# Expert gate and up products on unsplit float32 weights, with three sets of weight buffers

## The edit

Gate and up weights are no longer split: TensorE multiplies the float32 weights as they were loaded, with the turned rows in float32 as well. The splitting on ScalarE and VectorE is gone, and VectorE instead copies the turned hidden rows. All three matrices of an expert now have three buffers, one transfer per matrix; the norm stage requests the weights of experts 0 and 1. The gathered rows, the hidden rows and the output rows have two buffers each.

```diff
@@ -1411,52 +1411,51 @@
 
     r = {}
     W = KD * DE
-    raw = k.overlay("expert_raw", k.results_at, 3 * W)
-    parts = k.overlay("expert_parts", k.big_at, 4 * W, F32R)
-    second = k.overlay("expert_down", k.big_at + 4 * W, W)
-    rows = k.overlay("expert_rows", k.big_at + 6 * W, 2 * D)
 
     def tiles(ap, at, kk, n):
         return ap[:, at:at + kk * n].rearrange("p (k n) -> p k n", k=kk)
 
-    for i, (nm, kk) in enumerate((("wg", KD), ("wu", KD), ("wd", DE // P))):
-        r[nm] = tiles(raw, i * W, kk, W // kk)
-        if nm != "wd":
-            r[nm + "_hi"], r[nm + "_lo"] = [tiles(parts, (2 * i + j) * W, kk, W // kk) for j in range(2)]
-    r["down"] = [r["wd"], tiles(second, 0, DE // P, 2 * DE)]
-    r["xb"], r["yo"] = rows[:, 0:D], rows[:, D:2 * D]
-    r["hid"] = k.negb[:, 0:DE]
+    homes = (("expert_a", k.results_at), ("expert_b", k.work_at + 9312), ("expert_c", k.big_at))
+    r["slots"] = []
+    for nm, at in homes:
+        raw = k.overlay(nm, at, 3 * W)
+        r["slots"].append({n: tiles(raw, i * W, KD if n != "wd" else DE // P, DE if n != "wd" else 2 * DE)
+                           for i, n in enumerate(KINDS)})
+    for n in KINDS:
+        r[n] = r["slots"][0][n]
+    out = k.overlay("expert_out", k.work_at + 6144, 2 * D + 2 * DE)
+    r["yos"] = [out[:, s * D:(s + 1) * D] for s in range(2)]
+    r["hids"] = [out[:, 2 * D + s * DE:2 * D + (s + 1) * DE] for s in range(2)]
...
+    at = 32 + 2 * NE
+    turned = k.overlay("expert_rows_T", k.misc_at + at, 2 * D)
+    r["xT"] = [tiles(turned, s * D, KD, P) for s in range(2)]
+    rows = k.overlay("expert_rows", k.misc_at + at + 2 * D, 2 * D)
+    r["xbs"] = [rows[:, s * D:(s + 1) * D] for s in range(2)]
+    r["hT"] = tiles(k.overlay("expert_hidden_T", k.misc_at + at + 4 * D, DE), 0, DE // P, P)
+    r["xb"], r["yo"], r["hid"] = r["xbs"][0], r["yos"][0], r["hids"][0]
 
...
-    r["w_in"] = {n: [k.nc.alloc_semaphore(f"{n}{p}_in_{k.n_sems}") for p in range(2)] for n in KINDS[:2]}
-    r["down_in"] = [[k.nc.alloc_semaphore(f"down{s}{p}_in_{k.n_sems}") for p in range(2)] for s in range(2)]
+    r["w_in"] = [{n: k.nc.alloc_semaphore(f"{n}{s}_in_{k.n_sems}") for n in KINDS} for s in range(SLOTS)]
...
-def load_piece(k, layer, r, eng, n, p, e):
+SLOTS = 3
+
+
+def load_weight(k, layer, r, eng, n, e):
 
     src = k.io[{"wg": "moe_w_gate", "wu": "moe_w_up", "wd": "moe_w_down"}[n]]
-    w = (src[layer, bass.ds(e, 1)] if not isinstance(e, int) else src[layer, e:e + 1])
-    half = r[n].shape[1] // 2
-    dst = r["down"][e % 2] if n == "wd" else r[n]
-    landed = r["down_in"][e % 2][p] if n == "wd" else r["w_in"][n][p]
-    eng.dma_start(dst[:, p * half:(p + 1) * half, :],
-                  w.rearrange("a (k p) n -> p (a k) n", p=P)[:, p * half:(p + 1) * half, :]).then_inc(landed, 16)
+    eng.dma_start(r["slots"][e % SLOTS][n], src[layer, e:e + 1].rearrange("a (k p) n -> p (a k) n", p=P))\
+        .then_inc(r["w_in"][e % SLOTS][n], 16)
 
 
 THREE = ((0, 0), (0, 1), (1, 0))
@@ -1500,75 +1499,70 @@
 
 
     nc = k.nc
...
         @block.sync
         def _(sp):
             def load(n, e):
-                for p in range(2):
-                    if n != "wd":
-                        sp.wait_ge(lo_ok[n], 2 * e - 1 + p)
-                    elif e >= 2:
-                        sp.wait_ge(used[n], 2 * e - 3 + p)
-                    load_piece(k, layer, r, sp, n, p, e)
-
-            load("wg", 1)
-            load("wu", 1)
-            load("wd", 1)
+                if e >= SLOTS:
+                    sp.wait_ge(used[n], e - SLOTS + 1)
+                load_weight(k, layer, r, sp, n, e)
+
+            for e in range(2, NE):
+                load("wg", e)
+                load("wu", e)
+                load("wd", e)
+
+        @block.gpsimd
+        def _(pool):
+            def gather(e):
+                if e >= 2:
+                    pool.wait_ge(x_turned, e - 1)
+                gather_rows(k, pool, r["xbs"][e % 2], r["idxs"][:, e, :]).then_inc(x_in[e % 2], 16)
+
+            for xb in r["xbs"]:
+                pool.memset(xb, 0.0).then_inc(cleared, 1)
+            pool.wait_ge(cleared, 2)
+            gather(0)
+            gather(1)
             for e in range(NE):
                 if e + 2 < NE:
-                    load("wg", e + 2)
-                    load("wu", e + 2)
-                    load("wd", e + 2)
-
-        @block.gpsimd
-        def _(pool):
...
+                    gather(e + 2)
+                pool.wait_ge(y_ok, e + 1)
+                scatter_rows(k, pool, T, r["yos"][e % 2], r["idxs"][:, e, :]).then_inc(y_out[e % 2], 16)
+            for s in range(2):
+                pool.wait_ge(y_out[s], 16 * (NE // 2))
...
             def gate_up(n, e):
-                for p in range(2):
-                    pe.wait_ge(lo_ok[n], 2 * e + 1 + p)
-                    for kk in range(p * KD // 2, (p + 1) * KD // 2):
-                        mm = split_products(pe, k.ps[:, 0 if n == "wg" else 1, :], [x[:, kk, :] for x in r["xT"][e % 2]],
-                                            (r[n + "_hi"][:, kk, :], r[n + "_lo"][:, kk, :]), kk == 0, kk == KD - 1)
-                    mm.then_inc(used[n], 1)
+                weights_in(n, e)
+                for kk in range(KD):
+                    mm = pe.matmul(k.ps[:, 0 if n == "wg" else 1, :], r["xT"][e % 2][:, kk, :],
+                                   r["slots"][e % SLOTS][n][:, kk, :], start=(kk == 0), stop=(kk == KD - 1))
+                mm.then_inc(used[n], 1)
 
...
-                for p in range(2):
-                    pe.wait_ge(r["down_in"][e % 2][p], 16 * (e // 2 + 1))
-                    for half in range(2):
-                        c = slice(half * 512, (half + 1) * 512)
-                        for kk in range(p * DE // P // 2, (p + 1) * DE // P // 2):
-                            mm = pe.matmul(k.ps[:, 2 + half, :], r["hT"][:, kk, :], r["down"][e % 2][:, kk, c],
-                                           start=(kk == 0), stop=(kk == DE // P - 1))
-                    mm.then_inc(used["wd"], 1)
+                weights_in("wd", e)
+                for half in range(2):
+                    c = slice(half * 512, (half + 1) * 512)
+                    for kk in range(DE // P):
+                        mm = pe.matmul(k.ps[:, 2 + half, :], r["hT"][:, kk, :], r["slots"][e % SLOTS]["wd"][:, kk, c],
+                                       start=(kk == 0), stop=(kk == DE // P - 1))
+                mm.then_inc(used["wd"], 1)
 
         @block.scalar
         def _(act):
-            def high(n, p, e):
-                act.wait_ge(r["w_in"][n][p], 16 * (e + 1))
-                if e >= 1:
-                    act.wait_ge(used[n], 2 * e - 1 + p)
-                act.activation(piece(r[n + "_hi"], p), piece(r[n], p), ACT.Copy).then_inc(hi_ok[n], 1)
-
-            def high_rows_T(e):
-
+            def copy_rows_T(e):
                 act.wait_ge(x_turned, e + 1)
-                act.activation(r["xT"][e % 2][0], x_ps, ACT.Copy).then_inc(xhi_ok, 1)
+                act.activation(r["xT"][e % 2], x_ps, ACT.Copy).then_inc(xT_ok, 1)
+
+            def silu(e):
+                act.wait_ge(used["wg"], e + 1)
+                if e >= 2:
+                    act.wait_ge(h_turned, e - 1)
+                act.activation(r["hids"][e % 2], k.ps[:, 0, :], ACT.Silu).then_inc(silu_ok, 1)
 
             def copy_y(e):
-                act.wait_ge(used["wd"], 2 * e + 2)
-                if e >= 1:
-                    act.wait_ge(y_out, 16 * e)
-                act.activation(r["yo"], k.ps[:, 2:4, :].rearrange("p a n -> p (a n)"), ACT.Copy).then_inc(y_ok, 1)
-
-            def silu(e):
-                act.wait_ge(used["wg"], 2 * e + 2)
-                if e >= 1:
-                    act.wait_ge(h_turned, e)
-                act.activation(r["hid"], k.ps[:, 0, :], ACT.Silu).then_inc(silu_ok, 1)
-
...
+            copy_rows_T(0)
...
+            copy_rows_T(1)
             for e in range(NE):
-                if e >= 1:
-                    copy_y(e - 1)
-                if e + 2 < NE:
-                    high("wg", 0, e + 2)
-                act.wait_ge(h_turned, e + 1)
-                act.activation(r["hT"], h_ps, ACT.Copy).then_inc(hT_ok, 1)
                 if e + 1 < NE:
                     silu(e + 1)
                 if e + 2 < NE:
-                    high("wg", 1, e + 2)
-                    high("wu", 0, e + 2)
-                    high_rows_T(e + 2)
-                    high("wu", 1, e + 2)
-            copy_y(NE - 1)
+                    copy_rows_T(e + 2)
+                copy_y(e)
 
         @block.vector
         def _(dve):
...
+            for e in range(NE):
                 dve.wait_ge(silu_ok, e + 1)
-                dve.wait_ge(used["wu"], 2 * e + 2)
-                dve.tensor_tensor(r["hid"], r["hid"], k.ps[:, 1, :], ALU.mult).then_inc(hid_ok, 1)
-
-            low("wg", 0, 0)
-            low_rows_T(0)
-            for n, p, e in (("wg", 1, 0), ("wu", 0, 0), ("wu", 1, 0)):
```

(130 more changed lines are left out.)

## The computation

```python
def _moe(xf, router_w, router_bias, w_gate, w_up, w_down):
    ...
    def expert_block(args):
        xblk, e = args
        hid = jax.nn.silu(xblk @ w_gate[e]) * (xblk @ w_up[e])
        return hid @ w_down[e]

    yb = lax.map(expert_block, (xb, blk_e)).reshape(-1, d)
    y_sorted = yb[dest] * wts.reshape(-1)[order][:, None].astype(xf.dtype)
    return jnp.zeros_like(xf).at[tok].add(y_sorted)
```

## Baseline

| | |
|---|---|
| median of 3 runs | 3703.32 us (3686.86 to 3704.09) |
| the profiled execution | 3696.23 us, span 3694.4 us |
| mean granted TensorE clock | 0.864 of full speed |
| TensorE matmul busy (PE) | 3045.5 us, 82% of the span |
| VectorE busy (DVE) | 1706.9 us, 46% |
| ScalarE busy (ACT) | 1334.2 us, 36% |
| split on VectorE, line 1657 | 585.5 us in 256 instructions |
| split on ScalarE, line 1609 | 488.2 us in 256 instructions |
| first to last down product, layer 0 and layer 1 | 1692.4 to about 2336 us, and about 3009 to 3641 us |

### One profiled run, no edit

One profiled execution on the slowest core, in us unless ns is written; L12 is line 12 of the kernel. 1 busy time (PEld: TensorE's weight loads), 2 busy tenths in 40 slices (PEclk: granted clock), 3 DMA queues, 4 the chain that ended last, 5 costly groups with the idle time before them and its releaser, 6 DMA issues. The chain is left out here.

```text
span 3694.4 us, 30418 instructions
## 1 busy us (share of the span) xinstructions
PE 3045.5 (82%) x11814; PEld 2044.6 (55%) x11822; DVE 1706.9 (46%) x2036; ACT 1334.2 (36%) x1697; POOL 242.8 (7%) x184
## 2 busy tenths in 40 slices
PE   7788996689978887649999999385998469999993
PEld 2277673578844444546666666173445446666662
DVE  6742636232145454325555545336554345455553
ACT  5521331211133333105545445222442145454542
POOL 0000002100000000011111111000000011111110
PEclk9988758899987777859999999685999589999997
DMA  8910001022110101318888898310001368888893
GB/s 312 329 48 6 1 1 46 17 80 64 40 37 17 19 15 39 126 37 312 310 325 319 312 327 318 145 46 13 1 1 40 123 239 315 324 317 317 315 326 133
DMA packets 295695, 564.31 MB, mean 153 GB/s; under 512 B 64867, under 2 KB 79563, under 8 KB 295499
## 3 DMA queue, kind: packets, MB, share of 16 engines
q1 hardware_dynamic: 276479, 541.31, 41.4%
q0 software_dynamic: 19072, 21.05, 1.6%
HBM read 566.99 MB, written 41.44 MB: 165 GB/s over the span
## 5 line engine op out<-in xcount | busy, mean ns | idle before, releaser
L1657 DVE TENSOR_TENSOR expert_parts<-expert_raw,expert_parts 128x2048 fp32r<-128x2048 f32 x256 | 585.5, 2289 | 634.0 <-ACT expert_parts L1609 633.5
L1472 PE MATMUL ps<-expert_parts,expert_rows_T 128*128 128x512 f32 x3072 | 758.7, 403 | 62.5 <-issue 56.4
L1609 ACT ACTIVATE expert_parts<-expert_raw 128x2048 fp32r<-128x2048 f32 x256 | 488.2, 1910 | 646.4 <-DMA expert_raw<-in_moe_w_gate_dram 509.9
L1472 PEld LDWEIGHTS ps<-expert_parts,expert_rows_T 128*128 128x128 f32 x3072 | 573.5, 190 | 239.8 <-issue 101.4
L1599 PE MATMUL ps<-expert_down,expert_hidden_T 128*128 128x512 f32 x512 | 225.4, 593 | 2.5 <-ACT expert_rows L1620 2.4
L1599 PE MATMUL ps<-expert_raw,expert_hidden_T 128*128 128x512 f32 x512 | 225.0, 592 | 0.0
L1128 PE MATMUL ps<-xt,work 128*128 128x512 f32 x384 | 215.6, 721 | 1.8 <-ACT xt L1170 1.8
L347 PE MATMUL ps<-const,work 128*128 128x128 f32 x224 | 53.6, 420 | 185.0 <-DVE work L329 158.4
L1116 PE MATMUL ps<-const,misc 128*128 128x128 f32 x832 | 144.7, 315 | 59.9 <-ACT xt L1170 59.3
L1494 POOL DMA_INDIRECT pairs<-expert_rows,misc x64 | 118.8, 1856 | 1119.8 <-ACT expert_rows L1620 1119.8
L1116 PEld LDWEIGHTS ps<-const,misc 128*128 128x128 f32 x832 | 111.8, 163 | 123.0 <-issue 104.7
(11 more groups left out here) (296 smaller groups left out, 4378.6 us busy)
## 6 DMA issues: line engine op xcount, KB each, us to landing
expert_raw<-in_moe_w_gate_dram SPq DMA_DIRECT2D x128, 1024.0 KB, 9.6
expert_raw<-in_moe_w_up_dram SPq DMA_DIRECT2D x128, 1024.0 KB, 14.1
expert_raw<-in_moe_w_down_dram SPq DMA_DIRECT2D x64, 1024.0 KB, 4.8
expert_down<-in_moe_w_down_dram SPq DMA_DIRECT2D x64, 1024.0 KB, 4.8
mod_raw<-in_w_mod_dram SPq DMA_DIRECT2D x48, 1024.0 KB, 5.8
naqkv_raw<-in_ab_w_in_dram SPq DMA_DIRECT2D x24, 512.0 KB, 3.5
work<-pairs SPq DMA_DIRECT2D x20, 512.0 KB, 9.1
work<-mods SPq DMA_DIRECT2D x16, 512.0 KB, 7.0
```

Source lines behind the costliest of these rows:

```text
L1472: mm = pe.matmul(out, stat[a], move[b], start=(first and i == 0), stop=(last and i == 2))
L1609: act.activation(piece(r[n + "_hi"], p), piece(r[n], p), ACT.Copy).then_inc(hi_ok[n], 1)
L1657: dve.tensor_tensor(piece(r[n + "_lo"], p), piece(r[n], p), piece(r[n + "_hi"], p).bitcast(F32), ALU.subtract).then_inc(lo_ok[n], 1)
```

## Timing with the edit

The edit cost 3.0% of the run time.

| | before | after |
|---|---|---|
| median | 3698.62 us (4 runs, 3686.86 to 3704.09) | 3808.78 us (4 runs, 3796.27 to 3812.62) |
| ratio to before, 95% interval | | 1.0296 (1.0260 to 1.0333) |
| span of the profiled execution | 3694.4 us | 3808.0 us |
| TensorE busy | 3045.5 us, 82% | 3195.7 us, 84% |
| VectorE busy | 1706.9 us | 1103.3 us |

The kernel is 110 us slower. VectorE and ScalarE lost 1100 us of work together and TensorE gained 150 us. In the expert stages, where TensorE sets the time, only its own work and its idle time count.

What follows compares the result with a forecast made beforehand. TensorE, about 95% busy, was taken to set the pace in both expert stages. 3703 + 83 (experts) + 31 (norm stages) = 3817 us, with a little less at the stage starts 3808 us; range 3772 to 3842 us.

Steps and rivals of the forecast that it cites:

- The price of the product: Expert stages, TensorE: a float32 gate or up product takes 7.03 us against 5.85 us, together 2.36 us more per expert.
- The mean of single records as a trap: TensorE's gate and up products: mean durations of single records, 403 and 593 ns, overlap and must not be added up.
- The splitting as mostly off the path: Expert stages: splitting on ScalarE and VectorE costs TensorE only its idle time before products, 29.1 us in 29 experts, 1.0 each.
- The sum for the experts: Both expert stages: net +1.3 us for each of 64 experts, +83 us.
- the clock full: TensorE in the expert stages, 1700 to 2300 us: its clock is full, so nothing is to be regained there.
- The stage starts: Start of each expert stage: the first split disappears and buys some time back, taking the sum from 3817 to 3808 us.
- Three buffers add nothing: Expert stages' weight transfers: 6.29 MB in 22 us need 286 GB/s, below the 320 GB/s reached, so three buffers gain nothing.
- The norm stages: Row stores wait behind prefetched weights: another 6.29 MB at about 400 GB/s holds them 15.7 us longer in each, +31 us.
- 83 - 9 = 74 us: Expert stages: +83 us for 64 experts, less what the stage starts buy back (3817 to 3808 us).

## Afterwards

### Why the prediction was right, and where its steps were off

The forecast was 3808 us and slower; measured were 3808.78 us, 110 us over before. The main cause is the float32 product. It costs TensorE more than the three single-pass products that it replaces (7.03 us for a whole gate or up product in place of 5.85 us), in stages in which TensorE already sets the time. With nothing else changed (splitting, buffers and transfers left as they were), float32 gate and up products took the kernel from 3702.6 to 3783.1 us, +80.5 us. The second cause is the place of the deeper prefetch in the queue: with expert 1's weights requested in the router stage and not ahead of the row stores, the changed kernel took 3769.4 us in place of 3807.8 us. The traces put 29.6 us of this in the norm and router stages.

- **The price of the product, right.** The prediction took it from the down product, which was already unsplit and of the same size: 7.03 us against 5.85 us. The changed kernel's gate and up products take 7.03 us each. With three single passes put back on the new buffers, an expert took 2.25 us less in layer 0 and 2.60 us less in layer 1, around the forecast 2 x 1.18 = 2.36 us. By the Trainium skill ("FP8 and Floating Point Precision", TensorE Precision Notes) a true float32 product makes four passes of the array. The traces agree that it costs more than three: 7.03 us for 16 records against 5.7 to 6.0 us for 24 is a ratio of 1.17 to 1.23, below the 4/3 that is estimated by counting the page's four passes against three.
- **The mean of single records as a trap, right.** The page shows 403 ns for a single pass and 592 ns for half a float32 product, so that three of the one (1.21 us) look dearer than two of the other (1.18 us). Records of pipelined matmuls overlap. The length of a whole run of them is what counts.
- **The splitting as mostly off the path, right.** The forecast was that 1100 us less busy time on VectorE and ScalarE returns only TensorE's idle time before its products, 1.0 us per expert. With the splitting left out, three buffers and the short products kept, an expert took 1.29 us less than before in layer 0 and 1.24 us less in layer 1, with whatever the buffers gave in it. With the longer products alone and all splitting left in, that idle time fell from 29.1 to 2.6 us in 600 us.
- **The sum for the experts, some 10% too high.** Predicted were +1.3 us for each of 64 experts, +83 us, before an allowance for the stage starts; the expert stages grew by 75.5 us. Layer 1 came as forecast: 20.53 us per expert became 21.89 us, +1.36 us. Layer 0 had 20.93 us and grew by only 0.96 us, some 12 us less in 30 experts. Of these, 4 us are idle time of TensorE (34.0 us in 30 experts, 1.13 us each and not 1.0), and another 5 us (an estimate) are what three dips of its clock to half speed, of 3.4 us each, had cost the kernel before. The prediction called the clock full from a window in layer 1 and left the dips out. Longer products and no idle time make the same 21.89 us in both layers, whatever the stage had lost before.
- **The stage starts, wrong in sign.** The prediction took 9 us off its sum (3817 to 3808 us), as the first split disappears. The way to the first copied result became 3.0 and 3.9 us longer, for four of the five products on it are longer too. With the three single passes on the new buffers this way was 2.6 and 3.5 us shorter than before: what the prediction expected back was there, and the longer products took more than twice that.
- **"Three buffers add nothing", too strong.** Both with one expert prefetched and with float32 products, the new buffers without splitting took 3768.4 us and the old buffers with splitting 3783.1 us on the same chip. Of these 15 us the traces show about 10 us in the expert stages (656.6 us against 661.9 and 658.3 us for 30 experts, the rest at their ends); another 5 us lie ahead of layer 0's norm, in stages that are the same in both. With the short products the gain was larger (19.3 to 19.6 us per expert on the new buffers, 20.5 to 20.9 us before), but nothing waited for a split there either, and buffers and splitting were not separated.
- **The norm stages, right.** Predicted were 15.7 us in each, from 6.29 MB at 400 GB/s. The wait for the stores grew from 9.49 to 24.18 us and from 9.87 to 24.23 us, and norm and router together by 14.8 and 16.2 us. The Trainium skill ("DMA: Bandwidth & Descriptors", Queues, rings and completion order) says that each DMA engine takes the descriptors of a ring in order. The trace agrees: the store of the first rows, ready at about 1562 us, was requested at 1573.58 us, behind the requests for expert 1's weights, and VectorE went on at 1588.38 us, 14.8 us after that request. In the kernel before, such a store lands 2.6 us after its request in the median of ten.

That 3808 was met to within 1 us is luck. Its 83 - 9 = 74 us for the expert stages met the measured 75.5 us because two misses largely cancelled: layer 0 grew by some 12 us less than forecast, and the two stage starts grew by 6.9 us and did not shrink by 9 us. It also started from 3703 us, where the kernel before took 3698.6 us in its four runs. The two terms measured 75.5 + 31.0 = 106.5 us, and 7.1 us more of the profiled execution lie in stages that nothing changed.

### What to carry to other kernels

Compare forms of a product by the length of a whole run of them in the trace, with the granted clock beside it. Where TensorE is 95% busy, taking work off two other engines gives back little more than its 5% of idle time (here 6% of the time per expert, with the short products kept and the new buffers), and the longer products cost more than that: 2.36 us of 20.7 us, 11%. A prefetch is paid by whatever stands behind it in the queue: put it behind the stores that someone waits for and into a stretch in which the queue is idle, as here the router stage.

### What the runs showed that was not expected

- The transfers of weights had room left: 320 GB/s at a share of 0.89 in the kernel before, and 340 GB/s at 0.93 with shorter products on three sets of buffers.
- A request itself takes longer behind several others: the 2 MB request for expert 1's up weights, the fifth of its size in a row, took 7.50 us to issue in the norm stage, while the second in a row took 0.58 us at the start of the expert stage. The first row store was requested behind all six.
- The stages ahead of the experts took 1551.0 to 1559.2 us in different executions. In the window from 1000 to 1100 us the granted clock was 0.83 in the two shortest (1551.0 and 1551.9 us) and 0.78 to 0.80 in the five longer ones. Whether this accounts for the 9 us between the distance of the medians and that of the profiled executions stays open.
- The short dips of the granted clock to half, of 3.4 us each, stood in layer 0 of the two kernels with short products (three in the kernel before, one with three single passes on the new buffers), and in none of the five executions with float32 products, with 30 experts per layer looked at in each. Whether the longer products are the cause was not tested.
